# State space heads in pairs on the two column halves of TensorE

### Which function is being tuned?

```python
    acs = jnp.moveaxis(jnp.cumsum(a, axis=2), 2, -1)
    seg = jnp.exp(jnp.where(causal, acs[..., :, None] - acs[..., None, :], -jnp.inf))
    cb = jnp.einsum('bclgn,bcsgn->bcgls', cc, bc)
    y_diag = jnp.einsum('bcgjls,bcsgjp->bclgjp', cb[:, :, :, None] * seg, xdt)
    ...
    y = y_diag + y_off + xs * d_skip.astype(f32).reshape(SSD_GROUPS, hpg)[..., None]
    y = y.reshape(b, L, SSD_INNER) * jax.nn.silu(z.astype(f32))
```

### What does the change do?

The outputs are now made for two heads in one step, at every second chunk. For each of the three segments there are two matmuls, one per head, with the 64 weight columns of that head. The even head's result goes to partitions 0 to 63 of a bank, the odd head's to 64 to 127 of the same bank. VectorE takes a pair in one instruction of 128 partitions, where it used two of 64. The waits are counted in pairs.

```diff
-                def outputs(h):
-
-                    pe.wait_ge(side["decay_mix"], 16 * l + h + 1)
-                    if h >= 3:
-                        pe.wait_ge(side["y_taken"], 8 * l + (h - 3) // 2 + 1)
-                    weighted(B[h % 3], XT, slice(h // 2 * P, h // 2 * P + P), SE[:, h % 3]).then_inc(side["head_y"], 1)
+                def outputs(j):
+
+                    pe.wait_ge(side["decay_mix"], 16 * l + 2 * j + 2)
+                    if j >= 3:
+                        pe.wait_ge(side["y_taken"], 8 * l + j - 2)
+                    for n, (c, q0, w) in enumerate(SEG):
+                        for h in (2 * j, 2 * j + 1):
+                            r = 64 * (h % 2)
+                            last = pe.matmul(B[j % 3][r:r + 64, q0:q0 + w], XT[:, n, 64 * h:64 * h + 64], SE[:, h % 3, c:c + w],
+                                             start=n == 0, stop=n == 2)
+                    last.then_inc(side["head_y"], 2)
...
                 def head(i):
-                    if 1 <= i <= 16:
-                        outputs(i - 1)
+                    if i >= 2 and i % 2 == 0 and i <= 16:
+                        outputs(i // 2 - 1)
...
-                            act.wait_ge(side["head_y"], 16 * l + i - 2)
+                            act.wait_ge(side["head_y"], 16 * l + (i - 3) // 2 * 2 + 2)
...
-                    for h in (2 * j, 2 * j + 1):
-                        r = slice(64 * (h % 2), 64 * (h % 2) + 64)
-                        ins = stt(S8[r, j, :], XS[r, j, :], PV[r, c:c + 1], B[h % 3][r, 0:TOK], ALU.mult, ALU.add)
-                    ins.then_inc(side["y_taken"], 1)
+                    stt(S8[:, j, :], XS[:, j, :], PV[:, c:c + 1], B[j % 3][:, 0:TOK], ALU.mult, ALU.add)\
+                        .then_inc(side["y_taken"], 1)
```

### What does the profiler show before the change?

How to read it: one execution, slowest core, us unless ns; L and a number is a source line. 1 busy time by engine, 2 the same in 40 slices (tenths; PEclk the granted TensorE clock), 3 DMA queues, 4 the chain that set the end, 5 groups by cost and what they waited for, 6 DMA issues and landing times.

```text
span 2321.9 us, 40748 instructions
## 1 busy us (share of the span) xinstructions
PE 2205.2 (95%) x17014; PEld 2152.4 (93%) x17014; DVE 1567.6 (68%) x2571; ACT 1171.1 (50%) x1930; POOL 23.6 (1%) x32
## 2 busy tenths in 40 slices
PE   4989997989989999999999899999999999998998
PEld 3879897989989999999999899999999999998998
DVE  6867888586559597765556666487778746566763
ACT  2634445554444476535464544444756454555443
POOL 0000000000000000000000100010000000000000
PEclk8999998999999999999999999999999999999999
DMA  9868995256646554454534455545653535344653
GB/s 348 295 231 254 366 388 211 94 197 219 199 143 194 173 192 147 138 162 125 161 116 153 145 173 170 180 150 184 197 168 119 182 110 182 120 153 154 186 178 118
DMA packets 123142, 428.19 MB, mean 184 GB/s; under 512 B 14480, under 2 KB 18768, under 8 KB 122320
## 3 DMA queue, kind: packets, MB, share of 16 engines
q1 hardware_dynamic: 122960, 425.58, 56.2%
HBM read 422.87 MB, written 2.66 MB: 183 GB/s over the span
## 4 chain that ended last, share of the span: by engine, by line
PE 85%; DVE 5%; ACT 4%; DMA 4%; issue 1%; SPq 1%; DVEq 0%; ACTq 0%
PE stream L490 25%; PE stream L492 24%; PE stream L491 24%; PE stream L496 5%; PE side L627 2%; DMA raw<-in_ffn_up 2%; ACT w_hi L858 1%; PE side L620 1%; DMA raw<-in_ffn_down 1%; DVE w_lo L390 1%; DVE mod_raw L1335 1%; PE side L752 1%; DVE mod_raw_first L1335 1%; ACT L1035 1%; DMA mod_raw_first<-in_mod_w 0%
## 5 line engine op out<-in xcount | busy, mean ns | idle before, releaser
L490 PE MATMUL stream<-h_hi,w_hi 128*128 128x272 f32 (+2 forms) x3408 | 987.5, 290 | 28.8 <-DVE x_res L1395 10.0
L492 PE MATMUL stream<-h_hi,w_lo 128*128 128x272 f32 (+2 forms) x3408 | 975.5, 286 | 0.0
L491 PE MATMUL stream<-h_lo,w_hi 128*128 128x272 f32 (+2 forms) x3408 | 973.5, 286 | 0.0
L390 DVE TENSOR_TENSOR w_lo<-raw,w_hi 128x1024 fp32r<-128x1024 f32 (+1 forms) x650 | 781.0, 1207 | 170.4 <-ACT w_hi L858 168.3
L858 ACT CAST w_hi<-raw 128x1024 fp32r<-128x1024 f32 (+1 forms) x650 | 662.3, 1035 | 285.3 <-DMA raw<-in_ffn_down 103.0
L490 PEld LDWEIGHTS stream<-h_hi,w_hi 128*128 128x128 f32 x3408 | 646.1, 190 | 34.8 <-issue 27.8
L492 PEld LDWEIGHTS stream<-h_hi,w_lo 128*128 128x128 f32 x3408 | 646.0, 190 | 0.0
L491 PEld LDWEIGHTS stream<-h_lo,w_hi 128*128 128x128 f32 x3408 | 645.1, 189 | 0.6
L490 PE MATMUL stream<-f_hi,w_hi 128*128 128x256 f32 (+1 forms) x704 | 200.0, 284 | 2.7 <-DVE x_res L1395 2.2
L492 PE MATMUL stream<-f_hi,w_lo 128*128 128x256 f32 (+1 forms) x704 | 199.3, 283 | 0.0
L491 PE MATMUL stream<-f_lo,w_hi 128*128 128x256 f32 (+1 forms) x704 | 198.8, 282 | 0.0
(11 more groups left out here) (319 smaller groups left out, 2869.7 us busy)
## 6 DMA issues: line engine op xcount, KB each, us to landing
raw<-in_ffn_up SPq DMA_DIRECT2D x176, 512.0 KB, 3.7
mod_raw<-in_mod_w SPq DMA_DIRECT2D x96, 512.0 KB, 5.8
raw<-in_ffn_down SPq DMA_DIRECT2D x64, 512.0 KB, 3.8
raw<-in_a_cx SPq DMA_DIRECT2D x32, 512.0 KB, 3.9
raw<-in_up_a SPq DMA_DIRECT2D x32, 512.0 KB, 3.5
raw<-in_up_b SPq DMA_DIRECT2D x32, 512.0 KB, 3.5
raw<-in_up_c SPq DMA_DIRECT2D x32, 512.0 KB, 3.6
raw<-in_b_kq SPq DMA_DIRECT2D x32, 512.0 KB, 3.5
```

What stands on the lines that cost most here:

```text
L390: eng.tensor_tensor(w_lo[:, x.slot, 0:x.kb * P], raw[:, x.slot, 0:x.kb * P], w_hi[:, x.slot, 0:x.kb * P].bitcast(F32), ALU.subtract).then_ ...
L490: pe.matmul(ps, w_hi[:, x.slot, W], rhs[0][:, k, off:off + n], start=first, stop=False)
L491: pe.matmul(ps, w_hi[:, x.slot, W], rhs[1][:, k, off:off + n], start=False, stop=False)
L492: return pe.matmul(ps, w_lo[:, x.slot, W], rhs[0][:, k, off:off + n], start=False, stop=last)
```

### How long did it take before?

| | |
|---|---|
| time, median of 3 runs | 2322.11 us (2320.29 to 2323.74) |
| profiled execution: time, span | 2323.92 us, 2321.9 us |
| TensorE (PE) busy | 2205.2 us, 95% of the span |
| VectorE (DVE) busy | 1567.6 us, 68% |
| ScalarE (ACT) busy | 1171.1 us, 50% |
| HBM traffic | 428.19 MB, mean 184 GB/s |
| chain that ended last, by engine | PE 85%, DVE 5%, ACT 4%, DMA 4% |
| of it on line 627 (`weighted`, for three mixers) | 2% |

### What was expected?

TensorE was taken to bound the kernel where the heads run. Overlapping halves save 16 x 0.92 = 14.7 us, less 2 and 1.6 us, leaving about 11 us: 2311 us, between 2305 and 2322; faster 0.68, same 0.23, slower 0.09.

### What happened to the run time?

Run time stayed within half a per cent, down by 0.49%.

The kernel takes 2311.64 us (2310.19 to 2315.64) against 2322.11 us before, a ratio of the runs of 0.9951 with a 95% interval of 0.994 to 0.9962 (the two medians alone give 0.9955): 10.5 us less. The span of the profiled execution fell from 2321.9 to 2309.9 us.

What follows compares the result with a forecast made beforehand.

Steps and rivals of the forecast that it cites:

- TensorE sets the pace where the heads run: Beside the query and key projections TensorE is busy 64.00 of 64.00 and 72.00 of 72.00 us, so time saved shortens the kernel.
- a pair costs about what one head cost: In the heads' output matmuls, both column halves work at once, so a pair costs about 0.92 us; 14.7 us go.
- The two deductions: Taken off the 14.7 us at the pairs' matmuls: 2 us for ragged overlap and 1.6 us for changing the array's shape.
- a ragged overlap: Within a pair's matmuls, both passes of one head stand in line before the other head's; 0.13 us a pair, 2 us.
- changing the array's shape and back: Around each pair's matmuls on TensorE, the array's shape must change and change back; 0.1 us a pair, 1.6 us.
- VectorE's saved addition lies off the path: On VectorE beside the heads, one addition per pair replaces two; claimed off the path, with no time counted for it.
- three tiles, used in turn, are still enough: The ring of three decay tiles still turns: slots are released once per pair, but ScalarE refills a chunk later; no time counted.
- The strongest way to a slower kernel: In a pair's matmuls, halves run in line, six 0.1 us drains a pair, 9.6 us in all; about 2330 us, slower 0.09.
- 16 restarts saved: Within the slower case, fewer restarts of the stream after the heads' matmuls give back 1.4 us of the 9.6 us.

### Why was the prediction right, and in which step it was not?

The main cause of the measured 10.5 us is that the two column halves of TensorE work at the same time. Twelve passes of a pair take 0.93 us, where six of one head took 0.84; with the same twelve passes all put on one half they took 1.74 us, and the kernel was back at the time of before (ratio 1.0004). Putting two heads into one step without the halves saved nothing (ratio 0.9997).

- That TensorE sets the pace where the heads run, so that its time is paid in full: right. From the first pass of the group scores ahead of the heads to the last sum of squares behind them it now takes 72.2 us for 78.1 in the first layer and 70.8 for 76.1 in the second, and eight pairs at 0.73 us are 5.8.
- That a pair costs about what one head cost, 0.92 us, so that 16 pairs give 14.7 us back: right. (All 32 heads are 29.4 us by that price, not the 29.6 that was written, but only the half went into the sum.) After two deductions of 3.6 us together the forecast was 11 us, and the rhythm of the pairs gives 11.7.
- The two deductions themselves were mis-sized, and that their sum came out is luck. 2 us, 0.13 a pair, were for a ragged overlap, because both passes of one head would stand in line before the other head's. Nothing is ragged: two passes of 272 columns, one from each half, start within 0.01 us of each other. 1.6 us, 0.1 a pair, were for changing the array's shape and back. What a pair lost is 0.20 us, 3.2 in all, and it lies at the two ends of its passes: the step in front is 0.22 us for 0.13, the twelve passes take 0.09 us more than six did (0.05 between the first pass and the next, 0.04 behind the last), and the step behind is 0.23 us for 0.21. The longer step in front and the longer first pass stand just so where all twelve passes are put on one half, so they don't come from the overlap. That they are the price of the shape is likely, but no run shows it apart from the narrower weights. The Trainium skill, "TensorEngine Tiling (Array Packing)", section "Key Properties", says that a change of tiling mode drains TensorE; the trace agrees as far as the step in front of a pair is 0.22 us, where in front of a full-width head it was 0.13.
- That VectorE's saved addition lies off the path: this step failed. With the addition of a pair back in two instructions, and the fast matmuls kept, the kernel took 2322.33 us, a ratio of 0.9991 to before. TensorE then waited up to 1.85 us for VectorE ahead of the sum of squares that each group of heads ends with, and after that wait its matmuls came every 0.23 us instead of 0.13 for a while. With about as much other work taken from VectorE in exchange, the ratio was 0.9957, beside 0.9938 for the change on the same chip. VectorE's 54.63 us of work in 64.00 us of the heads had been read as room. It was room at the old pace: with two heads in one step at full width and two additions, TensorE waited for VectorE nowhere. Where TensorE needs 72.2 us for 78.1, the chain on VectorE through addition, gate and squares has to fit into the shorter time too. The single addition takes 0.5 us a pair off it, and even so TensorE waits once, for 0.5 us, in the second layer. In the Trainium skill, "TensorEngine Tiling (Array Packing)", section "PSUM Bottleneck" warns that tiling speeds up TensorE and not the evacuation of PSUM, which may become the bottleneck when TensorE is four times as fast. The trace agrees in part: the addition that takes a pair out of PSUM is one step of the chain behind the 1.85 us, but TensorE waited there for the squares of a group and nowhere for a bank of PSUM.
- That three tiles, used in turn, are still enough for the decay weights of the heads: right. In the trace after, TensorE waits for no decay tile, and ScalarE, which fills them, waits for no matmul to release one.
- The strongest way to a slower kernel, the two halves in line with a drain at each change between them, didn't come: it is ruled out by the two passes that start together. (It took off 1.4 us for 16 restarts saved. The step behind a head is 0.21 us for 0.13, so 16 of them save 1.3.)

So the time forecast was met because the change as a whole held both parts: the overlap, which makes the gain, and the single addition, which lets it through. The forecast counted on only the first; that the second came with it is luck.

What stays open: measured once more, the change took 2308.44 us where the kernel before took 2325.09 on the same chip, a ratio of 0.9938 (0.9919 to 0.9957), with the same 72.2 and 70.8 us at the heads. Its interval overlaps with that of the first measurement (0.994 to 0.9962), so the larger gain may be scatter. The spans of the two profiled executions, 2309.9 and 2305.6 us, differ in parts that the change doesn't touch, and no run shows what makes that difference. Nor is it shown what the last 0.8 and 1.8 us of the two layers are that the exchange of VectorE's work didn't bring back.

### What carries over to other kernels?

Where a matmul's product is half thrown away, give each half of the columns its own weights and moving data, and let matmuls of the two halves follow each other directly: in that order the second half was all but free (0.93 us for 0.84); with all matmuls of one half first, the two heads took 1.44 us. Before counting on such a gain, don't ask whether the engine behind has a free share at the old pace, but whether its chain between two hand-overs still fits at the new one. A wait that is added to TensorE can cost more than its length: one of 1.85 us cost 3.4 us, since the matmuls behind it ran at the lower clock for a while, where one of 0.44 us, with full clock behind it, cost 0.5.

### What did the hardware show that was not expected?

- Two passes of different halves start within the hundredth of a microsecond that the rows resolve (two passes of 0.443 us each fill 0.45 us together), also in float32, where each matmul takes two passes.
- The overlap isn't bound to strict program order: with all of the even head first, the odd head's first pass of 272 columns started ahead of the even head's second pass of 144. It didn't reach far: 0.30 us were won, where alternating between the heads won 0.81.
- Loading half as many weight columns (132 to 137 ns a load, for 187 to 193) brought nothing by itself: the twelve narrow passes on one half took 1.74 us, twelve full ones 1.76.
